# Softmax units of three attention mixers, run with one more unit between their steps

## The edit

Between the scoring of a unit and the turning of its probabilities there are now two slices instead of one, and the values are weighed three slices later instead of two. VectorE divides unit n-1 after the minimum of unit n, where it divided unit n; it copies the result of unit n-3, where it copied n-2. The probability and statistics buffers go from two to three, the rings of k and v from four to five. Two waits on the merging bank are counted for the new lag. The last units are finished after the last job. The program is also built with a smaller scratch area for DMA descriptors.

```diff
--- before.py
+++ after.py
...
 LAG = 2
-RQ, RK = 3, 4
+RQ, RK = 3, 5
+RP = 3
 BATCHES = {"memk": 1, "memv": 0, "A": 1, "B": 2, "M": 1}
...
         v_ring = sb("v_ring", [P, RK, 256])
-        prob = sb("prob", [P, 2, 2, 256])
+        prob = sb("prob", [P, RP, 2, 256])
         prob_t = sb("prob_t", [P, 2, 2, 2, P])
...
         head_rstd = sb("head_rstd", [P, 2, 10])
-        small = sb("small", [P, 2, 12])
+        small = sb("small", [P, RP, 12])
         parity = sb("parity", [P, 2])
...
                 return stats[:, g, t, h:h + 1], stats[:, g, t, 4 + h:5 + h]
-            return small[:, n % 2, e:e + 1], small[:, n % 2, 2 + e:3 + e]
+            return small[:, n % RP, e:e + 1], small[:, n % RP, 2 + e:3 + e]
 
...
                     low, total = unit_stats(n, e)
-                    src = scores[:, e, :] if kind == "M" else prob[:, n % 2, e, c0:256]
-                    if kind == "M" and n >= 2 and e == 0:
-                        act.wait_ge(prob_turned, n - 1)
-                    ins = act.activation(prob[:, n % 2, e, c0:256], src, ACT.Exp, bias=low, scale=-1.0, accum_out=total)
+                    src = scores[:, e, :] if kind == "M" else prob[:, n % RP, e, c0:256]
+                    if kind == "M" and n >= RP and e == 0:
+                        act.wait_ge(prob_turned, n - RP + 1)
+                    ins = act.activation(prob[:, n % RP, e, c0:256], src, ACT.Exp, bias=low, scale=-1.0, accum_out=total)
                     if e == 0:
...
                     act.wait_ge(sink_gap, b + 1)
-                    act.activation(small[:, n % 2, 4:6], small[:, n % 2, 4:6], ACT.Exp).then_inc(sink_exp, 1)
+                    act.activation(small[:, n % RP, 4:6], small[:, n % RP, 4:6], ACT.Exp).then_inc(sink_exp, 1)
 
...
                         exps(n)
-                        if n >= 1:
-                            copy_probs(n - 1)
+                        if n >= 2:
+                            copy_probs(n - 2)
                         n += 1
...
                     act.activation(merge["e"][:], merge["e"][:], ACT.Exp).then_inc(shift_exp, 1)
+            copy_probs(NU - 2)
             copy_probs(NU - 1)
...
                 dve.wait_ge(scored, n + 1)
-                if n >= 2:
-                    dve.wait_ge(prob_turned, n - 1)
+                if n >= RP:
+                    dve.wait_ge(prob_turned, n - RP + 1)
                 if kind == "M":
-                    dve.tensor_reduce(small[:, n % 2, 0:2], scores, AX.X, ALU.min).then_inc(min_done, 1)
+                    dve.tensor_reduce(small[:, n % RP, 0:2], scores, AX.X, ALU.min).then_inc(min_done, 1)
                     return
...
                     start = START_MIN if kind == "A" else neg_sink[:, u + 4 * e:u + 4 * e + 1]
-                    ins = dve.tensor_tensor_reduce(prob[:, n % 2, e, c0:256].rearrange("p (b n) -> p b n", n=P),
+                    ins = dve.tensor_tensor_reduce(prob[:, n % RP, e, c0:256].rearrange("p (b n) -> p b n", n=P),
                                                    scores[:, e, c0:256].rearrange("p (b n) -> p b n", n=P), mask, 1.0, start,
...
                     dve.wait_ge(min_done, n + 1)
-                    dve.tensor_tensor(small[:, n % 2, 4:6], small[:, n % 2, 0:2], neg_sink[:, u:u + 5:4],
+                    dve.tensor_tensor(small[:, n % RP, 4:6], small[:, n % RP, 0:2], neg_sink[:, u:u + 5:4],
                                       ALU.subtract).then_inc(sink_gap, 1)
...
                 dve.wait_ge(exp_done, n + 1)
-                total = small[:, n % 2, 2:4]
+                total = small[:, n % RP, 2:4]
                 if kind == "B":
                     dve.wait_ge(sink_exp, count_b(n) + 1)
-                    link(dve.tensor_tensor(small[:, n % 2, 6:8], total, small[:, n % 2, 4:6], ALU.add))
-                    total = small[:, n % 2, 6:8]
-                link(dve.reciprocal(small[:, n % 2, 8:10], total))
+                    link(dve.tensor_tensor(small[:, n % RP, 6:8], total, small[:, n % RP, 4:6], ALU.add))
+                    total = small[:, n % RP, 6:8]
+                link(dve.reciprocal(small[:, n % RP, 8:10], total))
                 c0 = 0 if has_prev(j) else P
                 for e in range(2):
-                    ins = dve.tensor_scalar(prob[:, n % 2, e, c0:256], prob[:, n % 2, e, c0:256],
-                                            small[:, n % 2, 8 + e:9 + e], None, ALU.mult)
+                    ins = dve.tensor_scalar(prob[:, n % RP, e, c0:256], prob[:, n % RP, e, c0:256],
+                                            small[:, n % RP, 8 + e:9 + e], None, ALU.mult)
                     if e == 0:
...
                         minima(n)
-                        divide(n)
-                        if n >= 2:
-                            copy_out(n - 2)
+                        if n >= 1:
+                            divide(n - 1)
+                        if n >= 3:
+                            copy_out(n - 3)
                         n += 1
...
                     merge_factors()
+            divide(NU - 1)
+            copy_out(NU - 3)
             copy_out(NU - 2)
...
                     for b in range(0 if has_prev(j) else 1, 2):
-                        ins = pe.transpose(prob_turn[:, e, b, :], prob[:, n % 2, e, b * P:(b + 1) * P], ident[:])
+                        ins = pe.transpose(prob_turn[:, e, b, :], prob[:, n % RP, e, b * P:(b + 1) * P], ident[:])
                 ins.then_inc(prob_turned, 1)
...
                     pe.wait_ge(o_done, n)
-                used = merges_before(*slot_of(min(n + 2, NU - 1)))
+                used = merges_before(*slot_of(min(n + 3, NU - 1)))
                 if used:
...
 
-                pe.wait_ge(o_done, units_scored(*MERGE_AT[m]) - 2)
+                pe.wait_ge(o_done, units_scored(*MERGE_AT[m]) - 3)
                 if m:
...
                         score(n)
-                        if n >= 1:
-                            turn_probs(n - 1)
                         if n >= 2:
-                            weigh_values(n - 2)
+                            turn_probs(n - 2)
+                        if n >= 3:
+                            weigh_values(n - 3)
                         n += 1
...
                         turn_factors(MERGE_AT.index((j, k)), j)
+            turn_probs(NU - 2)
+            weigh_values(NU - 3)
             turn_probs(NU - 1)
...
 
-    nc = _bacc.Bacc("TRN2", target_bir_lowering=False, num_devices=1)
+    nc = _bacc.Bacc("TRN2", target_bir_lowering=False, num_devices=1, dynamic_dma_scratch_size=1024)
     arrays, args = {}, []
...
         a = _np.ascontiguousarray(inputs[name])

```

## What the kernel has to compute

```python
h = rmsnorm(x, attn_norm[l])
proj = h @ w_in[l]                       # 1024 tokens x 3584 columns
o_a = dilated_mixture_attn(...)          # 3 groups x 4 heads, dilations 1, 4, 16, merged by softmax weights
o_b = sink_swa_gqa(...)                  # 8 query heads, 2 key heads, window 128, learned sinks
o_m = memory_attn(...)                   # 4 heads of 128, 256 memory tokens
...
# each of them, for a block of 128 queries:
p = jnp.exp(s - lse[..., None])          # s: 128 x 256 scores, masked; lse with the sink in mixer B
o = jnp.einsum('nhgbqk,nhbkd->nhgbqd', p.astype(v.dtype), vw)
...
x = x + merged @ w_out[l]
x = x + conv_ffn(rmsnorm(x, ffn_norm[l]), ...)
```

## Baseline

| | before |
|---|---|
| time, median of 3 (lowest to highest) | 1941.5 us (1940.16 to 1942.53) |
| the profiled execution's own time | 1938.49 us |
| span of the profiled execution | 1936.7 us |
| TensorE busy | 1828.1 us (94%) |
| VectorE busy | 711.4 us (37%) |
| ScalarE busy | 552.4 us (29%) |
| GpSimd busy | 623.9 us (32%) |
| mean granted TensorE clock | 0.983 |

### One profiled run, no edit

The page is one execution under the profiler, slowest core; times in us unless marked ns, Lnnn a source line. Parts: engine busy times, 40 slices in busy tenths (PEclk is TensorE's granted clock), DMA queues, the critical chain, the costliest instruction groups (busy, mean ns, idle before and its releaser), DMA issues. The chain is left out here.

```text
span 1936.7 us, 23330 instructions
## 1 busy us (share of the span) xinstructions
PE 1828.1 (94%) x8937; PEld 1510.0 (78%) x8937; DVE 711.4 (37%) x1304; ACT 552.4 (29%) x1055; POOL 623.9 (32%) x535
## 2 busy tenths in 40 slices
PE   4789999998877979999999998999999999999999
PEld 3577999986665768888888886888888888888887
DVE  4634223235666540220025432234234333433443
ACT  4434223233344432232211222222212221222121
POOL 5445334354232212122224543233213322331222
PEclk8899999999999999999999998999999999999999
DMA  5202002000001004233245630222112201210102
GB/s 196 90 33 66 1 1 66 1 18 14 1 14 32 1 8 127 87 98 98 76 147 155 197 109 17 71 66 65 31 34 65 64 14 52 65 44 21 43 23 87
DMA packets 116654, 116.08 MB, mean 60 GB/s; under 512 B 14492, under 2 KB 95068, under 8 KB 116572
## 3 DMA queue, kind: packets, MB, share of 16 engines
q1 hardware_dynamic: 116572, 114.97, 19.4%
HBM read 98.11 MB, written 16.84 MB: 59 GB/s over the span
## 5 line engine op out<-in xcount | busy, mean ns | idle before, releaser
L1855 PE MATMUL ps<-act_hi,f_hi 128*128 128x512 f32 x704 | 278.6, 396 | 6.3 <-DVE f_lo L1623 6.3
L1855 PE MATMUL ps<-act_hi,f_lo 128*128 128x512 f32 x704 | 277.0, 393 | 0.0
L1855 PE MATMUL ps<-act_lo,f_hi 128*128 128x512 f32 x704 | 274.8, 390 | 0.0
L1623 POOL TENSOR_TENSOR f_lo<-ffn_area,f_hi 128x1024 fp32r<-128x1024 f32 x65 | 155.4, 2425 | 87.3 <-ACT f_hi L1704 87.3
L1045 PE MATMUL ps<-w_hi,act_hi 128*128 128x512 f32 x320 | 159.7, 499 | 8.1 <-DVE attn_out L727 5.3
L1855 PEld LDWEIGHTS ps<-act_hi,f_hi 128*128 128x128 f32 x704 | 132.9, 189 | 33.8 <-DVE f_lo L1623 6.6
L1855 PEld LDWEIGHTS ps<-act_hi,f_lo 128*128 128x128 f32 x704 | 132.7, 188 | 31.2
L1810 DVE TENSOR_TENSOR attn_out<-ps,attn_out 128x512 f32<-128x512 f32 x160 | 106.5, 687 | 136.6 <-PE ps L1875 136.5
L1855 PEld LDWEIGHTS ps<-act_lo,f_hi 128*128 128x128 f32 x704 | 132.7, 188 | 29.8
L1523 PE MATMUL ps<-act_hi,g_hi 128*128 128x512 f32 x384 | 151.3, 394 | 3.1 <-DVE g_lo L1458 3.1
L1523 PE MATMUL ps<-act_lo,g_hi 128*128 128x512 f32 x384 | 151.9, 396 | 0.0
(11 more groups left out here) (203 smaller groups left out, 3576.3 us busy)
## 6 DMA issues: line engine op xcount, KB each, us to landing
ffn_area<-in_w_up_dram SPq DMA_DIRECT2D x44, 512.0 KB, 4.0
gates<-gate SPq DMA_DIRECT2D x24, 512.0 KB, 3.1
gate<-gates SPq DMA_DIRECT2D x24, 512.0 KB, 3.8
g_raw<-in_w_gate_dram SPq DMA_DIRECT2D x23, 512.0 KB, 4.6
ffn_area<-in_w_down_dram SPq DMA_DIRECT2D x22, 512.0 KB, 3.7
attn_out<-in_x_dram SPq DMA_DIRECT2D x16, 512.0 KB, 5.9
attn_out<-in_w_in_dram SPq DMA_DIRECT2D x20, 384.0 KB, 3.8
w_raw<-in_w_in_dram SPq DMA_DIRECT2D x12, 384.0 KB, 3.7
```

The lines of the kernel that those rows point to most:

```text
L1623: eng.tensor_tensor(f_lo[:, b, :], f_raw[b], f_hi[:, b, :].bitcast(F32), ALU.subtract).then_inc(f_lo_done[b], 1)
L1855: ins = pe.matmul(ps[:, 2 * q + half, :], w[:, q, k * P:(k + 1) * P], a[:, k, half * 512:(half + 1) * 512], start=(k == 0 and i == 0), sto ...
```

## On the chip

New time over old: 0.9911, so faster.

| | before | after |
|---|---|---|
| median of four runs | 1941.09 us | 1922.9 us |
| lowest to highest | 1940.16 to 1942.53 us | 1921.37 to 1928.87 us |
| span of the profiled execution | 1936.7 us | 1920.7 us |
| mean granted TensorE clock | 0.983 | 0.982 |

The ratio of the times is 0.9911, with a 95% interval from 0.9889 to 0.9933: faster by 0.9%, 17 to 18 us, clear of noise.

The account below looks back on a forecast made before the run. TensorE was taken to set the pace, waiting on VectorE and ScalarE in B's units and merging. Waits of 4.6 + 5 + 5 + 1 (about 16), plus 2 for clock, less 1 for drain: 1941.5 - 17, about 1924.5 us, range 1915 to 1935.

Parts of the forecast that it names:

- The wait for k: TensorE's wait for the copy of k where B's units run: about 5 of 6.6 us were to go.
- The merging steps: TensorE's waits ahead of the turned factors: 5 us off the 10.4 for the result copy, 1 off the 12.9 for the spread.
- The divided probabilities: TensorE's wait for divided probabilities in the stretch of B's units and merging: all 4.6 us were to vanish.
- The clock: TensorE's granted clock in the same stretch: shorter pauses were to bring back at most 5 us, counted as 2.
- The drain: The extra unit to be finished at the end was to cost about 1 us.
- The strongest way to the other side: ScalarE's unchanged spread takes up every wait VectorE frees; drain and later result copies add: about 1946 us; slower: chance 0.04.

## Looking back

### Why the prediction was right

**The main cause.** VectorE works its program in order, and before the change it stood still ahead of each division until ScalarE had the exponentials of the same unit: 30 waits for 35.2 us where the units of B run. That held up the copy of k, the result copy ahead of the merging factors and the next minimum, on which TensorE waited. With the new kernel and that one wait put back, no work moved, the time is 1941.25 us, the time of before (ratio 1.0002, 0.9986 to 1.0017), and TensorE's waits of 6.8 us for k and 10.0 us for the result copy are back. That is the whole gain of 18 us, to within about 3 us of noise. The Trainium skill, page "TensorE: Matmul & The Clock Gate", section "Architectural detail: the array is 16× 32×32, not 1× 128×128", says of ScalarE and VectorE that their queues are strictly first in, first out; the run with the wait put back agrees, since TensorE again waited 6.8 us for the copy of k, which stands behind the added wait and needs nothing of it.

What lies behind the wait decides its price. The wait also stood in the units of M, 16 times for 19.7 us, and is gone there too; the time from the end of B's units to the gate block was 88.9 us before and is 90.6 now. All of the gain comes from the waits in B's units.

**What each part is worth.** The deeper lag on TensorE with the division left at its unit gave nothing (1942.96 us, ratio 1.0003). More buffers gave nothing (1940.47 us, ratio 0.999). The new order of VectorE without the lag cost 137 us (2078.38 us), because TensorE then waited for each division; with the division ahead of the minimum it cost 45 us (1987.02 us). The lag does not make time. It is the price of moving the division, and so are the buffers that it requires. The prediction named the right part, though it did not say that half of the change without the other would be a loss.

**Where.** It expected the gain only where B's units and the merging run. That stretch, from the first to the last sink subtraction of B's units on VectorE, went from 178.0 to 161.8 us; what lies behind the attention stayed at 1213 us.

**The terms.** The forecast of 1924.5 us was made from waits of 4.6, 5, 5 and 1 us and 2 us of clock, less 1 us for the drain. The outcome was 1922.9 us. The mechanism was right, but that the number came so close is in part luck, since the sizes were off in opposite directions:

- The wait for k: 5 us expected, but all 6.6 us went. A kernel with VectorE's wait put back only ahead of the copy of k had that wait at 6.4 us again and took 1929.09 us, by estimate 4 to 6 us more than without it (the intervals of the two times overlap); in its trace the stretch of B's units is 7.6 us longer.
- The merging steps: 5 us expected where TensorE waited for the result copy and 1 us where it waited for the spread, 6 in all. They went from 23.3 us (10.4 + 12.9) to 20.7 us (twelve waits, all for the spread): 2.6 us won. Set side by side, the five steps that had waited for the result copy went from 10.4 to 6.4 us, 4.0 won and nearly the 5 expected. The seven that had waited for the spread went from 12.9 to 14.3 us: 1.4 lost where 1 was to be won. A likely reading, which no run isolates, is that TensorE comes to these steps earlier, its own waits ahead of them being shorter, while ScalarE's chain keeps its length as the prediction said.
- The divided probabilities: 4.6 us expected, 4.6 gone, 1.8 us of it back as a wait for ScalarE's copy of the turned ones. The wait was gone as well in the kernel with the deeper lag and the division left at its unit, and that one gained nothing, so by itself this term did not pay.

TensorE's listed waits between 440 and 630 us fell from 36.4 us (12.9 + 10.4 + 6.6 + 4.6 + 1.5 + 0.4) to 24.6 us (20.7 + 1.8 + 0.9 and three of 0.4). That is 11.8 of the 16.2 us. All idle time of TensorE in the stretch of B's units, short gaps included, fell by 12.5 us (36.8 to 24.3); the sum of the waits had been put at 16.

**The clock.** 2 us were expected, and it was nearer 4. In the stretch of B's units TensorE was busy 141.2 us at a mean granted clock of 0.94 before, and is busy 137.5 us at 0.96 now, with practically the same matmuls (994 and 988 recorded). These 3.7 us and the 12.5 us of idle time are the 16.2. The granted clock says the same: 0.06 of 178.0 us are 10.7 us of missing clock, 0.04 of 161.8 are 6.5. No run isolated this term, and it rests on one traced execution of each kernel. The Trainium skill, same page, section "HAM oscillation — how this bites in real kernels", says of a matmul kernel that its waits for transfers between short batches of matmuls, longer ones than those here, throttle the clock again, so that the next batch starts cold. The trace agrees with this for some of the waits only: at one merging step the transposes took 0.98 us after a wait of 2.03 us before the change and take 0.63 us after one of 1.17 us now, but at another, after a wait of 2.04 us before the change, they took 0.66 us.

**The drain.** 1 us was expected for the extra unit. Outside the stretch of B's units the two traced executions are equal, 1758.7 us (1936.7 - 178.0) before and 1758.9 after, so its net cost is too small to be seen here. The 1.7 us that were given back between the end of that stretch and the gate block have two parts. With the deeper lag TensorE has the 12 matmuls of one more unit to do there (465 recorded, 453 before): the two kernels in which the wait was put back, whose granted clock was 1.00 in this stretch, were busy 79.0 and 79.3 us in it, where before the change it was 77.7 us, and took 90.0 and 90.6 us for it. In the new kernel it is 80.6 us, because three groups of matmuls at the end of the projections ran at a lower clock (2.08, 1.06 and 1.37 us, where the same took 1.13, 0.66 and 1.06 us before: 1.7 us); 1.2 us less of idle time made up for part.

The strongest way to the other side, in which the spread takes up all that VectorE gives free, was seen in part: of the 23.3 us of waits at the merging steps only 2.6 went, but at the copy of k nearly everything was kept.

### What to carry to other kernels

When an engine that works in order waits for a short result of another engine in the middle of its list, look at what lies behind that wait and not only at how long it is: 1.2 us thirty times on an engine that was busy 37% of the span cost 18 us on TensorE, and sixteen more of the same length, in units where TensorE waited for little behind them, cost nothing. Moving the dependent step one unit later pays only if whoever consumes it also moves one unit back, with the buffers for it; the parts cost 0, 0 and 137 us alone and gained 18 us together. And where several engines deliver to one step, the wait that is listed names the last alone, so from a listed wait one takes off only what lies between the last supplier and the next: of 10.4 us, 4.0 went.

### What the runs showed that was not expected

- Putting the division at the head of the next slice, which removes the standing still as well, was expected to gain and lost 45 us: VectorE reached it only behind its other work. In the merging steps these were multiplications (1.07 and 1.04 us in one of them); in the units of M it was the normalisation of the next queries, for which VectorE waited 3.32 us for ScalarE and 1.41 us for GpSimd. TensorE's wait for divided probabilities, 6.1 us in the whole attention before, was 52.1 us between 400 and 760 us. In its trace, 13.8 us were lost in the stretch of B's units and 33.3 us behind it, up to the gate block.
- The merging steps that had waited for the spread wait longer now, 14.3 us instead of 12.9.
- The clock does not follow the length of the last wait alone. After a wait of 2.55 us at the end of the projections before the change, TensorE's score matmuls took 1.13 us; after one of 2.46 us at the same place after it, they took 2.08 us:

```profile
705.28 1.13 PE L1103 MATMUL ps<-k_mem,q_ring 128*128 128x256 f32 x4 [2.55 <-ACT prob L642]
```

```profile
686.99 2.08 PE L1108 MATMUL ps<-k_mem,q_ring 128*128 128x256 f32 x4 [2.46 <-ACT prob L643]
```

The second line is from the kernel after. In its stretch from 684 to 690 us the granted clock is 0.75, half of the time at the lower of the two levels (1.2 GHz instead of 2.4); why it fell there and not before the change stays open.
